# Down products finished tile by tile, with squares summed on VectorE and one pass over x for two norms

**Trace summary.** One profiled execution on the slowest core, in us unless ns is written; L12 is line 12 of the kernel. 1 busy time (PEld: TensorE's weight loads), 2 busy tenths in 40 slices (PEclk: granted clock), 3 DMA queues, 4 the chain that ended last, 5 costly groups with the idle time before them and its releaser, 6 DMA issues.

```text
span 2678.8 us, 51419 instructions
## 1 busy us (share of the span) xinstructions
PE 2479.5 (93%) x21636; PEld 2402.8 (90%) x21636; DVE 1873.9 (70%) x2215; ACT 1114.1 (42%) x1179; POOL 96.7 (4%) x184
## 2 busy tenths in 40 slices
PE   4899977999999999999979998999999999999997
PEld 4899747989999999999879887888999999999997
DVE  6988878777777767777668666667877544555544
ACT  3344323355543334443343345433554533344432
POOL 0020000000000000000000000000000000000000
PEclk8999968999999999999989999989999999999999
DMA  8988825957776877777748322216576445455442
GB/s 363 421 313 333 310 79 208 357 189 282 269 295 260 340 265 281 278 272 294 270 180 327 116 102 94 92 65 252 215 272 250 179 167 188 173 178 183 173 174 109
DMA packets 87914, 613.56 MB, mean 229 GB/s; under 512 B 9576, under 2 KB 13168, under 8 KB 14320
## 3 DMA queue, kind: packets, MB, share of 16 engines
q1 hardware_dynamic: 64608, 442.95, 44.2%
q0 software_dynamic: 23184, 168.83, 16.7%
HBM read 607.54 MB, written 4.21 MB: 228 GB/s over the span
## 4 chain that ended last, share of the span: by engine, by line
PE 82%; DVE 12%; ACT 3%; issue 2%; DMA 1%; SPq 0%; DVEq 0%; ACTq 0%
PE ps L693 24%; PE ps L694 24%; PE ps L695 24%; DVE first_raw L1493 2%; PE ps L690 2%; DVE w_lo L1481 2%; DMA first_raw<-in_ada_stream 1%; PE ps L579 1%; PE ps L826 1%; ACT w_hi L1020 1%; DVE rstd L1512 1%; PE ps L473 1%; DVE tmp L1520 1%; DVE xbc L1625 1%; PE ps L723 1%
## 5 line engine op out<-in xcount | busy, mean ns | idle before, releaser
L693 PE MATMUL ps<-h_hi,w_hi 128*128 128x256 f32 x4480 | 1287.0, 287 | 78.3 <-DVE h_lo L1606 33.7
L694 PE MATMUL ps<-h_lo,w_hi 128*128 128x256 f32 x4480 | 1278.1, 285 | 0.0
L695 PE MATMUL ps<-h_hi,w_lo 128*128 128x256 f32 x4480 | 1277.3, 285 | 0.0
L693 PEld LDWEIGHTS ps<-h_hi,w_hi 128*128 128x128 f32 x4480 | 870.4, 194 | 87.5 <-DVE h_lo L1606 35.8
L1477 DVE TENSOR_TENSOR w_lo<-w_raw,w_hi 128x2048 fp32r<-128x2048 f32 x307 | 701.6, 2288 | 337.5 <-ACT w_hi L1014 337.4
L1014 ACT CAST w_hi<-w_raw 128x2048 fp32r<-128x2048 f32 x306 | 582.4, 1908 | 726.7 <-DMA w_raw<-in_w_stream 718.9
L694 PEld LDWEIGHTS ps<-h_lo,w_hi 128*128 128x128 f32 x4480 | 871.0, 194 | 0.4
L695 PEld LDWEIGHTS ps<-h_hi,w_lo 128*128 128x128 f32 x4480 | 870.6, 194 | 0.0
L693 PE MATMUL ps<-hid_hi,w_hi 128*128 (+1 forms) x1408 | 397.4, 282 | 21.8 <-issue 21.8
L694 PE MATMUL ps<-hid_lo,w_hi 128*128 (+1 forms) x1408 | 397.5, 282 | 0.0
L695 PE MATMUL ps<-hid_hi,w_lo 128*128 (+1 forms) x1408 | 397.0, 282 | 0.0
(11 more groups left out here) (333 smaller groups left out, 1521.7 us busy)
## 6 DMA issues: line engine op xcount, KB each, us to landing
w_raw<-in_w_stream SPq DMA_DIRECT2D x376, 1024.0 KB, 4.9
ada_raw<-in_ada_stream POOLq DMA_DIRECT2D x160, 1024.0 KB, 7.1
first_raw<-in_ada_stream SPq DMA_DIRECT2D x32, 1024.0 KB, 10.1
x<-in_x_t SPq DMA_DIRECT2D x1, 2048.0 KB, 10.1
x_kept<-x SPq DMA_DIRECT2D x1, 2048.0 KB, 7.3
out_t<-x SPq DMA_DIRECT2D x4, 512.0 KB, 2.7
ada_c<-in_c SPq DMA_DIRECT2D x1, 1024.0 KB, 4.8
ada_c<-in_c POOLq DMA_DIRECT2D x1, 1024.0 KB, 5.0
```

Source lines behind the costliest of these rows:

```text
L693: mm(o, hi, r_hi, start=first, stop=False, **kw)
L694: mm(o, hi, r_lo, start=False, stop=False, **kw)
L695: return mm(o, lo, r_hi, start=False, stop=last, **kw)
```

**Old kernel.**

| what | before |
|---|---|
| median of 3 runs | 2680.48 us (2678.86 to 2681.39) |
| the profiled execution: time, span | 2680.76 us, 2678.8 us |
| TensorE busy (PE) | 2479.5 us, 93% |
| VectorE busy (DVE) | 1873.9 us, 70% |
| ScalarE busy (ACT) | 1114.1 us, 42% |
| chain that ended last | PE 82%, DVE 12%, ACT 3% of the span |
| a weight unit, from issue to landing | median 4.9 us |

**Reference program.**

```python
def first_block(x, c, ...):
    ...
    x = x + gate_f * conv_ffn(h, w_up[l], conv_w[l], conv_b[l], w_down[l])
    return rms_norm(x, final_norm_g)

def second_block(x, c, ...):
    mod = silu(c) @ w_ada[l] + b_ada[l]
    sh1, sc1, gt1, sh2, sc2, gt2 = split(mod, 6)
    h = rms_norm(x, norm1_g[l]) * (1.0 + sc1) + sh1
    p = h @ w_in[l]
    ...                      # LoRA columns, pooling, RWKV scan, w_out
    h = rms_norm(x, norm2_g[l]) * (1.0 + sc2) + sh2
    x = x + gt2 * conv_ffn(h, w_up[l], conv_w[l], conv_b[l], w_down[l])
    return rms_norm(x, norm_f_g)

def rms_norm(x, g):
    return x * rsqrt(mean(x * x, axis=-1) + 1e-6) * g

def conv_ffn(h, w_up, conv_w, conv_b, w_down):
    g, val = split(causal_dwconv(h @ w_up, conv_w, conv_b), 2)
    return (silu(g) * val) @ w_down
```

**Change tried.** In the last down product of each block, the last four units are done tile by tile: for each of the 16 output tiles, TensorE runs all four units, then tells VectorE, which adds that tile to x (in pairs); ScalarE squares it, VectorE adds the squares up, and TensorE sums over the channels only the collected sum and the last two tiles' squares. units_used rises by four at the end of the block. Between the blocks, both x squared and (x times final_g) squared are collected, so that both norms' variances come from one pass: the second norm reads the unscaled x with a combined gain, and the first norm's scaling of x runs behind the second norm on VectorE. The splits of the first two LoRA units move into and behind that norm; the loop that prepares gains and mu1 moves ahead of the tile additions.

```diff
@@ -324,7 +324,7 @@
             return made[name]
 
 
-        STATS = [16, 4, 4, 8, 16, 16, 16, 16, 16]
...
@@ -332,6 +332,13 @@
         def first_pair(q):
 
             return (SHIFT_M, SCALE_M)[q % 2] + q // 2
+
+        def squares(k, n):
+
+            return conv_y[:].rearrange("p a b t -> p (a b t)")[:, 2 * T * (k % 4):2 * T * (k % 4) + n * T]
+
+        def square_sum(n):
+            return silu_g[:].rearrange("p a t -> p (a t)")[:, 0:n * T]
 
         def ada_after(pairs, i):
 
@@ -726,7 +733,7 @@
                         last.then_inc(units_used, 1)
                 return body
 
-            def down(u0, hc0, e_next, n):
+            def down(u0, hc0, e_next, n, name=None):
 
                 pe.wait_ge(act_evac, e_next + 2)
                 pe.wait_ge(dve_evac, e_next + 2)
@@ -745,8 +752,30 @@
                                          skip_group_check=True)
                         last.then_inc(units_used, 1)
                 body(0, True)
-                with pe.Fori(1, n // 4) as b:
+                with pe.Fori(1, n // 4 - (name is not None)) as b:
                     body(b)
+                if name is not None:
+                    b = n // 4 - 1
+                    pe.wait_ge(hid_lo_s, 2 * b + hc0 + 2)
+                    pe.wait_ge(lo_ready, 4 * b + u0 + 4)
+                    for j in down_order(e_next):
+                        w = slice(j * P, j * P + P)
+                        for i in range(4):
+                            w_h, w_l = w_hi[:, slot_of(i, u0)], w_lo[:, slot_of(i, u0)]
+                            last = three(ps[:, j // 2, (j % 2) * T:(j % 2) * T + T], w_h[:, w], w_l[:, w],
+                                         hid_hi[:, 4 * b + i], hid_lo[:, 4 * b + i], False, False, skip_group_check=True)
+                        last.then_inc(S(name + "_tile"), 1)
+                    pe.wait_ge(S(name + "_tile"), KT)
+                    pe.nop().then_inc(units_used, 4)
+
+            def sums(name, n):
+
+                pe.wait_ge(S(name + "_sum"), KT - 3)
+                mm(ps[:, 0, 0:n * T], ones[:], square_sum(n), start=True, stop=False)
+                for k in (KT - 2, KT - 1):
+                    pe.wait_ge(S(name + "_sq"), k + 1)
+                    last = mm(ps[:, 0, 0:n * T], ones[:], squares(k, n), start=False, stop=k == KT - 1)
+                last.then_inc(S(name + "_sums"), 1)
 
             def opens(n):
 
@@ -862,9 +891,8 @@
             chunk_runs(pe, 0, 1, UP1B, chunk(U_UP1B, UP1B, N_F1, "cols"))
             pe.wait_ge(down_evac, 4)
             chunk_runs(pe, 1, FFN_B, UP1B, chunk(U_UP1B, UP1B, N_F1, "cols"))
-            down(U_DN1B, FFN_A, C_LORA, 2 * FFN_B)
-            stat(5)
-            stat(6)
+            down(U_DN1B, FFN_A, C_LORA, 2 * FFN_B, "mid")
+            sums("mid", 2)
             opens(C_LORA)
             lora_tile(0)
             lora_tile(1)
@@ -904,12 +932,12 @@
             stat(7, (12, 13, 14, 15), 7)
             chunk_runs(pe, 0, FFN_A, UP2A, chunk(U_UP2A, UP2A, N_F2, "cols"))
             down(U_DN2A, FFN_A + FFN_B, UP2B, 2 * FFN_A)
-            pe.wait_ge(down_evac, 10)
+            pe.wait_ge(down_evac, 6)
             chunk_runs(pe, 0, 1, UP2B, chunk(U_UP2B, UP2B, N_F2, "cols"))
-            pe.wait_ge(down_evac, 12)
+            pe.wait_ge(down_evac, 8)
             chunk_runs(pe, 1, FFN_B, UP2B, chunk(U_UP2B, UP2B, N_F2, "cols"))
-            down(U_DN2B, 2 * FFN_A + FFN_B, UP2B + FFN_B, 2 * FFN_B)
-            stat(8)
+            down(U_DN2B, 2 * FFN_A + FFN_B, UP2B + FFN_B, 2 * FFN_B, "end")
+            sums("end", 1)
 
         def wkv_act(act, A, hi_unit, evac, i):
             both = groups(i)
@@ -1022,11 +1050,9 @@
             def chunk_done(c, u0):
                 act.wait_ge(units_used, 4 * c + (u0 + 4 + 2))
 
-            def stat(s, tiles, dst_free, down_done=None):
+            def stat(s, tiles, dst_free):
                 act.wait_ge(n_lo, dst_free)
                 for k, src in enumerate(tiles):
-                    if down_done is not None and k % 4 == 0:
-                        act.wait_ge(down_evac, down_done + k // 4 + 1)
                     q = sq_base[s] + k
                     if q >= 4:
                         act.wait_ge(sq_used, q - 3)
@@ -1215,16 +1241,26 @@
             down(U_DN1A, 2 * FFN_A, U_UP1B)
             stream(U_UP1B, UP1B, 0, FFN_B, hidden(UP1B, U_UP1B, FFN_A, "fcw"), U_DN1B)
             down(U_DN1B, 2 * FFN_B)
+
+            def tile_squares(name, n, order):
+                for k, j in enumerate(order):
+                    act.wait_ge(S(name + "_out"), k + 1)
+                    if k >= 4:
+                        act.wait_ge(S(name + "_sum"), max(k - 4, 1))
+                    dst = squares(k, n)
+                    last = A(dst[:, 0:T], x[:, j], ACT.Square)
+                    if n == 2:
+                        last = A(dst[:, T:2 * T], x[:, j], ACT.Square, scale=pcol("final_g", j))
+                    last.then_inc(S(name + "_sq"), 1)
+
+            tile_squares("mid", 2, down_order(C_LORA))
+            root(5)
+            root(6)
             hi_unit(U_LORA)
+            shifts = [mod[:, MODS + SHIFT_M + k:MODS + SHIFT_M + k + 1] for k in range(KT)]
+            norm(N_H2, 0, shifts[0:4])
             hi_unit(U_LORA + 1)
-            stat(5, [x[:, k] for k in down_order(C_LORA)], N_F1 + 16, down_done=4)
-            root(5)
-
-
-            act.wait_ge(x_ready, 16)
-            stat(6, xs, N_F1 + 16)
-            root(6)
-            norm(N_H2, 0, [mod[:, MODS + SHIFT_M + k:MODS + SHIFT_M + k + 1] for k in range(KT)])
+            norm(N_H2 + 4, 4, shifts[4:KT])
 
             def lora_evac(tiles, c):
                 act.wait_ge(units_used, U_LORA + tiles[-1] + 3)
@@ -1286,7 +1322,7 @@
             down(U_DN2A, 2 * FFN_A, U_UP2B)
             stream(U_UP2B, UP2B, 0, FFN_B, hidden(UP2B, U_UP2B, 2 * FFN_A + FFN_B, "fcw2"), U_DN2B)
             down(U_DN2B, 2 * FFN_B)
-            stat(8, [x[:, k] for k in down_order(0)], N_F2 + 16, down_done=12)
+            tile_squares("end", 1, down_order(0))
             root(8)
 
         def wkv_dve(dve, steps, lo_unit, evac, add_half, i):
@@ -1512,13 +1548,15 @@
                 V.reciprocal(rstd[:, s % 2], rstd[:, s % 2]).then_inc(rstd_ready, 1)
                 dve.wait_ge(rstd_ready, s + 1)
 
-            def norm(n0, s, src, gains, shifts, dst):
+            def norm(n0, s, src, gains, shifts, dst, lo_unit=None, unit=None):
 
                 for k0 in range(0, len(src), 4):
                     dve.wait_ge(n_lo, n0 + k0)
                     for k in range(k0, k0 + 4):
                         stt(out=tmp[:, (n0 + k) % 4], in0=src[k], scalar=gains[k], in1=rstd[:, s % 2], op0=ALU.mult,
                             op1=ALU.mult).then_inc(n_t, 1)
+                    if unit is not None and k0 == 0:
+                        lo_unit(unit)
                     for k in range(k0, k0 + 4):
                         dve.wait_ge(n_hi, n0 + k + 1)
                         stt(out=h_lo[:, dst + k], in0=tmp[:, (n0 + k) % 4], scalar=shifts[k],
@@ -1812,6 +1850,22 @@
                        ALU.subtract).then_inc(hid_lo_s, 1)
                 return (taps, product, rest)
 
+            def down_by_tile(gate0, order, name, n):
+
+                def add_square(k):
+                    dve.wait_ge(S(name + "_sq"), k + 1)
+                    if k > 1:
+                        dve.wait_ge(S(name + "_sum"), k - 1)
+                    tt(square_sum(n), square_sum(n) if k > 1 else squares(0, n), squares(k, n), ALU.add).then_inc(S(name + "_sum"), 1)
+
+                for k, j in enumerate(order):
+                    dve.wait_ge(S(name + "_tile"), k // 2 * 2 + 2)
+                    stt(out=x[:, j], in0=ps[:, j // 2, (j % 2) * T:(j % 2) * T + T], scalar=mod[:, gate0 + j:gate0 + j + 1],
+                        in1=x[:, j], op0=ALU.mult, op1=ALU.add).then_inc(S(name + "_out"), 1)
+                    if k >= 3:
+                        add_square(k - 2)
+                dve.wait_ge(S(name + "_out"), KT)
+
             def down(u0, n, gate0, p0, pairs, e_next, done, u_next=None):
                 def body(b, first):
                     for i in range(4):
@@ -1826,18 +1880,17 @@
                 else:
                     with dve.Fori(1, n // 4) as b:
                         body(b, 0)
-                if u_next is not None:
-                    lo(0, 0, u_next)
-                if done % 8 == 4:
-                    mod_bias(gate0, KT)
+                if done is None:
+                    return
+                lo(0, 0, u_next)
+                mod_bias(gate0, KT)
                 dve.wait_ge(units_used, u0 + n + 2)
                 for k, j in enumerate(down_order(e_next)):
                     last = stt(out=x[:, j], in0=ps[:, j // 2, (j % 2) * T:(j % 2) * T + T], scalar=mod[:, gate0 + j:gate0 + j + 1],
                                in1=x[:, j], op0=ALU.mult, op1=ALU.add)
                     if k % 4 == 3:
```

(44 more changed lines are left out.)

**After the run.** The edit hardly moved the run time (+0.3%).

| | before | changed |
|---|---|---|
| median (8 runs each) | 2679.85 us (2677.7 to 2683.66) | 2687.14 us (2681.37 to 2694.73) |
| ratio | | 1.003, 95% interval 1.002 to 1.004 |
| the profiled execution: time, span | 2680.76 us, 2678.8 us | 2688.09 us, 2686.4 us |
| TensorE busy | 2479.5 us | 2466.7 us |
| DMA on the chain that ended last | 1% | 3% |

The change made the kernel slower by about 7 us. To see where, both traces are cut at the same events: the cast by ScalarE of the last unit of each block's down product (the load in front of it starts when the unit before the last four is done), and VectorE's first use of the pooled sums (pool_raw), behind the stage between the blocks. First the three marks in the timelines of before, then of the changed kernel (start us, duration us, engine, line).

A forecast was written before the change was run, and what follows sets the result against it. TensorE was taken to set the pace at one 128x256 matmul per 0.12 us, with a serial chain behind the products. The middle's gain of about 4 us and the end's loss of about 3.5 us gave -0.5 us: 2680.0 us, range 2669 to 2692.

The forecast's parts named there:

- a loss of 3.5 us at the end of the kernel: End: fewer sums behind the last tile take about 8 us off, less the uncovered wait and clock; loses about 3.5 us.
- a gain of 4 us in the middle: Between the blocks: sums and scaling leave the path before the norm; less wait, clock and queue, about 4 us gained.
- a clock at half speed through most of both blocks: Both tile-by-tile blocks: strongest way to slower, giving 2692 us; slower as a whole had chance 0.26.
- The main cause of the loss: Both places: the first tile needs the fourth unit, uncovering about 9 us of wait, plus 2.5 us of clock in each.
- the term of the loads behind the store of x: Middle, behind the third LoRA tile: its successors' loads queue behind the store of x, which waits for the scaling: 1 us.
- 16.5 us gained less 11.6 us lost: Middle, at the third LoRA tile: about 16.5 us left of the gain, from which 11.6 us is taken.

**Why the prediction was wrong.**

The prediction was 2680.0 us, within 0.2% of before as the likeliest case, from a loss of 3.5 us at the end of the kernel and a gain of 4 us in the middle (between the blocks). Measured were 2687.14 us against 2679.85 us, ratio 1.003 (1.002 to 1.004): slower. That the time still lies in the range of 2669 to 2692 us is luck, since the upper end stood for a clock at half speed through most of both blocks; the trace shows half speed for about 6 of 25 us in the middle and 3 of 24 us at the end.

**The main cause of the loss was foreseen, and its size was about right.** A block that does its first output tile over all four last units can't start before the fourth one's weights are there, and their load is issued only when the unit before the block is done. Unit by unit, three units of work hid this; tile by tile, nothing does. The prediction put 9 us of wait and 2.5 us of clock on each place. The trace showed waits of 9.5 and 9.3 us. Behind them the four units took 25.4 and 24.0 us instead of the 22.4 us that the prediction worked out at full clock. With this wait alone put into the kernel before, it took 2702.49 us against 2680.41 us, +22.1 us for both places (forecast: 23). In that kernel, which goes on unit by unit behind the wait, the four units took the same 25.4 and 24.0 us, so the tile order's additions and squares cost TensorE nothing there. With only three units in the block, so that one unit of work hides part of the load, the waits fell by 10 us together, and the kernel took 2676.69 us, 0.9988 of before.

**The end was right.** Three sums instead of 16 stand behind the last tile. From the cast of the last unit to the span's end the kernel took 43.8 us, against 41.0 us before: +2.8 us, forecast +3.5. The wait alone cost 10.8 us in this stretch, so the rest of the change earned 8.0 us, as forecast (8).

**The step that failed is the middle, and in it the term of the loads behind the store of x, put at 1 us.** It cost 6 us. Up to the third LoRA tile the forecast held: 16.5 us gained less 11.6 us lost is 4.9 us, and counted from the cast of the last unit the changed kernel started this tile 4.8 us earlier (66.0 us against 70.8 us; before, 1372.75 plus 48 matmuls of 0.12 us). All of the loss comes behind it. The store waits for the scaled x, and the change moves the end of the scaling from 1345.6 to 1368.6. The prediction named the store, but not the six other loads behind it on the same queue: the issue of all seven took from 1368.60 to 1374.68, 4.4 MB were issued ahead of the stage's fifth weight unit (2048 + 1024 + 512 + 448 + 256 + 128 + 128 KB), and this unit landed 10.42 us after its issue, where 4.9 us is the median. In the kernel before, the store and four of the loads had landed by 1359.0, 14 us before the fifth unit's load was issued. TensorE stood 4.18 us for the unit, and its granted clock was 0.83 over the 10 us behind. With the loads of the fifth and sixth unit put ahead of the store, the stretch from the cast of the last unit to VectorE's first use of the pooled sums (behind the stage between the blocks) fell from 156.6 to 150.6 us, the wait was gone, and the kernel took 2681.31 us, 1.0003 of before: the time that the prediction had given.

The Trainium skill (DMA: Bandwidth & Descriptors, Queues, rings and completion order) says that each DMA engine takes the descriptors of one issuing engine's ring in order. The trace agrees: the eight transfers landed in the order of their issue, the store at 1376.1, the load behind it at 1378.6 and the unit at 1385.1. The 16 DMA engines were busy throughout (share 1.01 and 1.05 from 1370 to 1382). What of the delay is due to the order and what to the full engines wasn't separated; issuing the unit first avoids both.

**A smaller term was left out.** The prediction had the third LoRA tile wait for the scaling, but at full clock behind it. TensorE waited 4.40 us, and behind it the granted clock was 0.50 from 1370 to 1376, about 5 us in which a matmul takes twice its time: an estimated 2.5 us lost. Of the 8.5 us between the 4.8 us ahead at this tile and the 3.7 us lost in the middle, the queue's 6.0 us leave 2.5 us. The sizes agree; no run changed this clock alone.

**What stays open.** Whether the scaling's place costs anything by itself: with the scaling moved behind the third and fourth split as well, the kernel took 2678.48 us (0.9984 to 1.0002 of before), not told apart from 1.0003 (0.9993 to 1.0013) with the loads alone. The third tile's wait went, and VectorE waited 8.38 us for a constant of the pooling instead, on the queue behind the same store.

**What to carry to other kernels.**

Turning the order of a blocked product from one weight block after the other to one output tile after the other makes the first tile need all the blocks at once: count, from the event that frees the last slot, the load and every conversion behind it, and see how much work is left to hide it. Where less than that is left, take fewer blocks into the turned order (three instead of four gave 11 us back here). And when a step moves later, list everything in program order behind the transfer that waits for it: the weights that stood behind a store and six other loads cost 6 us here, until they were issued first.

**What the runs showed of the hardware.**

The issue of seven transfers took 6.1 us of the queue's time (0.33 us for a store of 2 MB, but 1.27 us for a load of 448 KB), so the issue time did not go by the size. It isn't fixed for a transfer either: the same load of 448 KB took 0.47 us to issue in the kernel with the scaling moved back. The Trainium skill (DMA: Bandwidth & Descriptors, Issuing engines are not separate DMA queues) calls the issuing time usually small relative to the DMA itself; here it was 6.1 of the 16.5 us from the store's issue to the fifth unit's landing.

After 9.5 us of standing still TensorE came back at a granted clock of 0.50, 0.21 us per matmul instead of 0.12, and ran so for about 6 us; after 9.3 us at the end of the kernel it ran so for only about 3 us (2647.0 to 2649.9). Waits of 4.40 us and 4.18 us also cost clock: 0.50 from 1370 to 1376 behind the first, 0.83 over the 10 us behind the second.
